# Own rows read by VectorE through a register; own and last output tiles in homes beside the ring; the query's norm applied behind its product

**Trace summary.** How to read it: one execution, slowest core, us unless ns; L and a number is a source line. 1 busy time by engine, 2 the same in 40 slices (tenths; PEclk the granted TensorE clock), 3 DMA queues, 4 the chain that set the end, 5 groups by cost and what they waited for, 6 DMA issues and landing times.

```text
span 955.9 us, 16263 instructions; the slowest of 8 cores (949.1 to 955.9 us)
## 1 busy us (share of the span) xinstructions
PE 781.7 (82%) x6570; PEld 700.9 (73%) x6570; DVE 689.8 (72%) x1178; ACT 476.0 (50%) x814; POOL 120.2 (13%) x131
## 2 busy tenths in 40 slices
PE   4999999999999999999999999999987994500000
PEld 3877699999999998768899999999976653100000
DVE  3695468877878889954547888888876653587677
ACT  4565457655556667974647655555643432100000
POOL 0000000000000006200000000000051001077760
PEclk9999999999999999998999999999999998755555
DMA  8552255555555554253037555555566437189994
GB/s 267 186 187 100 67 175 175 180 191 184 188 188 183 192 170 141 89 160 105 1 104 240 179 190 186 186 189 182 194 202 210 185 135 257 55 275 327 316 336 157
DMA packets 48314, 172.85 MB, mean 181 GB/s; under 512 B 5520, under 2 KB 6928, under 8 KB 47984
## 3 DMA queue, kind: packets, MB, share of 16 engines
q1 hardware_dynamic: 36672, 129.93, 40.6%
q0 software_dynamic: 10800, 39.33, 12.7%
q10 hardware_dynamic: 768, 2.57, 1.1%
HBM read 170.62 MB, written 0.13 MB: 179 GB/s over the span
## 4 chain that ended last, share of the span: by engine, by line
PE 70%; DVE 9%; POOL 8%; DMA 6%; issue 4%; ACT 3%; POOLq 0%; DVEq 0%; SPq 0%; ACTq 0%
PE ps L583 10%; PE ps L585 10%; PE ps L584 9%; POOL arena L1932 7%; PE ps L613 6%; PE ps L611 6%; PE ps L612 6%; PE ps L1319 3%; PE ps L823 2%; DMA arena<-peer_v,ids 2%; DVE ring_lo L568 2%; DMA early<-stream 2%; DMA ring<-stream 2%; PE ps L630 1%; PE ps L1071 1%
## 5 line engine op out<-in xcount | busy, mean ns | idle before, releaser
L583 PE MATMUL ps<-ffn_x_hi,ffn_hi 128*128 128x256 f32 x672 | 188.6, 281 | 0.0
L585 PE MATMUL ps<-ffn_x_hi,ring_lo 128*128 128x256 f32 x672 | 188.3, 280 | 0.0
L584 PE MATMUL ps<-ffn_x_lo,ffn_hi 128*128 128x256 f32 x672 | 187.2, 279 | 0.0
L568 DVE TENSOR_TENSOR ring_lo<-ring,ffn_hi 128x1024 fp32r<-128x1024 f32 x132 | 160.2, 1217 | 3.3 <-ACT ffn_hi L561 3.1
L561 ACT ACTIVATE ffn_hi<-ring 128x1024 fp32r<-128x1024 f32 x132 | 138.9, 1055 | 36.0 <-PE ps L613 29.9
L583 PEld LDWEIGHTS ps<-ffn_x_hi,ffn_hi 128*128 128x128 f32 x672 | 126.0, 188 | 0.1
L584 PEld LDWEIGHTS ps<-ffn_x_lo,ffn_hi 128*128 128x128 f32 x672 | 126.0, 187 | 0.0
L585 PEld LDWEIGHTS ps<-ffn_x_hi,ring_lo 128*128 128x128 f32 x672 | 125.8, 187 | 0.0
L1415 PE MATMUL ps<-xT,cst 128*32 128x256 f32 x16 | 1.9, 634 | 122.0 <-DVE xT L2658 122.0
L613 PE MATMUL ps<-hT_hi,ring_lo 128*128 128x256 f32 x352 | 98.9, 281 | 0.0
L612 PE MATMUL ps<-hT_lo,ffn_hi 128*128 128x256 f32 x352 | 98.6, 280 | 0.0
(11 more groups left out here) (592 smaller groups left out, 1983.1 us busy)
## 6 DMA issues: line engine op xcount, KB each, us to landing
ring<-stream SPq DMA_DIRECT2D x241, 512.0 KB, 3.5
arena<-stream POOLq DMA_DIRECT2D x8, 512.0 KB, 9.2
prm<-params SPq DMA_DIRECT2D x1, 1060.0 KB, 14.5
xT<-x_in ACTq DMA_DIRECT2D x2, 512.0 KB, 8.8
arena<-keys ACTq DMA_DIRECT2D x1, 1024.0 KB, 9.9
early<-stream POOLq DMA_DIRECT2D x2, 512.0 KB, 17.4
cst<-consts SPq DMA_DIRECT2D x1, 969.0 KB, 17.6
arena<-arena SPq DMA_DIRECT2D x4, 128.0 KB, 2.4
```

What stands on the lines that cost most here:

```text
L568: nc.vector.tensor_tensor(ring_lo[:, n % RING, :], ring[:, n % RING, :], W_HI[name][tile % HI].bitcast(F32), ALU.subtract).then_inc(lo_ok, 1)
L583: nc.tensor.matmul(ps[:, bank, 0:width], w_hi[:, c, :], x_hi[:, c, :], start=(c == 0), stop=False)
L584: nc.tensor.matmul(ps[:, bank, 0:width], w_hi[:, c, :], x_lo[:, c, :], start=False, stop=False)
L585: last = nc.tensor.matmul(ps[:, bank, 0:width], w_lo[:, c, :], x_hi[:, c, :], start=False, stop=(c == KC - 1))
```

**Timings so far.**

- device time, median of 3: 958.89 us (958.64 to 961.4)
- profiled execution, its own time: 957.81 us
- span of its slowest core (core 0): 955.9 us
- span of all cores: 949.1 to 955.9 us, mean granted clock 0.916 to 0.922
- PE, DVE, ACT, POOL busy: 82%, 72%, 50%, 13% of the span
- TensorE idle, 700 to 752 us of the span: 10.2 of 52 us
- DMA share and rate, 752 to 770, 770 to 791 us: 0.53 and 193 GB/s, 0.35 and 126 GB/s
- DMA share and rate, 796 to 822 us: 0.75 and 253 GB/s
- DMA share and rate, 836 to 926 us: 0.96 and 310 GB/s
- last `in` tile used by TensorE: 791.7 us
- VectorE: first MAX8, first 16 ids of a partition: 826.33 us, 835.4 us
- VectorE: MAX8, FIND_INDEX8, 256-element tensor operation: 0.33, 0.33, 0.42 us
- `ring_lo` split, 128x1024, mean of 132: 1.217 us

**Reference program.**

```python
def second_block(x, ...):
    h_res = concat([meta, x])                       # 16 meta rows + 256 tokens
    hn = rmsnorm(h_res, norm_mix); z = hn @ w_in    # q, k, v, o gate, fq, fk, fv, ...
    y_m = _mlstm(...); y_f = _forgetting_attention(...)
    h_res = (h_res + concat([y_m, y_f]) @ w_out)[:, N_META:]
    return h_res + _peer(rmsnorm(h_res, norm_ffn), ...)

def _peer(x, w_query, sub_keys, u_emb, v_emb):      # 8 heads, 2 x 128 keys, 16 experts a head
    scores = einsum((x @ w_query), sub_keys)
    val, idx = top_k(scores, 16)                    # per half
    cand = val[0][:, None] + val[1][None, :]
    top_s, pos = top_k(cand, 16); ids = cand_id[pos]; gate = softmax(top_s)
    act = gelu(einsum(u_emb[ids], x))
    return einsum(gate * act, v_emb[ids])
```

**Patch.** The own rows are now slices of `xT`, `mix_x_hi` + `mix_x_lo`, `r_long` and `r_rows` at an offset that VectorE loads into a register; GpSimd's mask products and VectorE's are gone. The five tiles `q0` to `q3` and `fq0` leave the ring and are loaded into the five early homes. These homes get their `peer_q` tiles once `fq0` is used; two more `peer_q` tiles go into `xT`, six late ones as before. The last two output tiles go into `xsn` and `xgain`. TensorE turns the un-normalised rows for the query product, and the norm scales the product. The ids come in fours of 8, and the last 4 `peer_v` rows and the residual are added by TensorE; the two halves of the output are copied and stored by VectorE and ScalarE.

```diff
-AHEAD_FREE, AHEAD_LATE = 5, 6
-MIX_ORDER = ("in0 in1 in2 in3 in4 q0 q1 in5 q2 q3 in6 fq0 fq1 in7 fq2 fq3 "
-             "in8 og0 in9 og1 in10 og2 in11 og3 in12 in13 in14 in15").split()
+PE_LAST = 4
+AHEAD_FREE, AHEAD_X, AHEAD_LATE = 5, 2, 6
+MIX_ORDER = "in0 in1 in2 in3 in4 in5 in6 fq1 in7 fq2 fq3 in8 og0 in9 og1 in10 og2 in11 og3 in12 in13 in14 in15".split()
+OWN_ORDER = "q0 q1 q2 q3 fq0".split()
+OUT_RING = 6
...
 # SyncE, the stream
+                if n == mixed_at("in8"):
+                    sp.wait_ge(sums_done, 6)
+                    for i, home in enumerate(out_home):
+                        sp.dma_start(home, stream[plan["out_ahead"][0] + i]).then_inc(once_in, 16)
...
 # TensorE
-            pe.wait_ge(own_ok, OWN_Y)
+            pe.wait_ge(xn_ok, OWN_Y)
...
-            pe.wait_ge(xsn_ok, 1)
             for c in range(KC):
-                last = nc.tensor.transpose(ps[:, 6, c * OWN:(c + 1) * OWN], xsn[0:OWN, c * P:(c + 1) * P], ident[0:OWN, 0:OWN])
+                if c == 0:
+                    pe.wait_ge(res_ok, 1)
+                if c == KC // 2:
+                    pe.wait_ge(own_in, 1)
+                last = nc.tensor.transpose(ps[:, 6, c * OWN:(c + 1) * OWN], x_own[0:OWN, c * P:(c + 1) * P], ident[0:OWN, 0:OWN])
...
+                if k == 5:
+                    pe.wait_ge(xsn_ok, 1)
+                    nc.tensor.matmul(ps[:, 2, 0:1], con("spread")[0:OWN, :], colw[0:OWN, PRSTD:PRSTD + 1], start=True, stop=True).then_inc(pq_done, 1)
...
-            pe.wait_ge(used, 4 * PK)
+            pe.wait_ge(fin_ok, 1)
+            for i in range(PE_LAST):
+                n = 4 * PK - PE_LAST + i
+                pe.wait_ge(rows_in[n % GRING], 16 * (n // GRING + 1))
+                for s in range(HPC):
+                    last = nc.tensor.matmul(strip(3, s, QUARTER), foldv[:, i, :], gathered[:, n % GRING, quarter(s)], start=False,
+                                            stop=(i == PE_LAST - 1), tile_position=(0, s * OWN))
+                if i == PE_LAST - 2:
+                    pe.wait_ge(used, 4 * PK - PE_LAST)
+                    fold(0)
+                    fold(1)
...
 # GpSimd
             for i in range(AHEAD_FREE):
+                pool.dma_start(ahead[i], stream[plan["own_ahead"][0] + i]).then_inc(ahead_in, 16)
+            pool.wait_ge(xn_ok, OWN_X)
+            pool.wait_ge(small_done, GH + 3)
+            pool.wait_ge(ahead_in, 16 * AHEAD_FREE)
+            for i in range(AHEAD_FREE, AHEAD_FREE + AHEAD_X):
                 pool.dma_start(ahead[i], stream[n_tiles + i]).then_inc(ahead_in, 16)
-            plink(nc.gpsimd.tensor_tensor(chosen, blocks, bcast(sel.unsqueeze(1).unsqueeze(3), KC, NCORE, OWN), ALU.mult))
...
+            pool.wait_ge(pq_done, FQ0_DONE)
+            for i in range(AHEAD_FREE):
+                pool.dma_start(ahead[i], stream[n_tiles + i]).then_inc(ahead_in, 16)
...
-                if n < 2 * PK and n % PK == 0:
-                    pool.wait_ge(ids_ok, n // PK + 1)
+                if n < 2 * PK and n % 8 == 0:
+                    pool.wait_ge(ids_ok, n // 8 + 1)
...
 # VectorE
+            dve.wait_ge(late_in, 32)
+            first_own = nc.vector.value_load(owt[0:1, oplan["first"][0]:oplan["first"][0] + 1].bitcast(I32), min_val=0, max_val=SEQ - OWN)
...
+            own_cols = bass.ds(first_own + (META - CONVP), OWNC)
+            nc.vector.tensor_tensor(ysel, xT[:, :, bass.ds(first_own, OWN)], bcast(par("g_final").unsqueeze(2), KC, OWN), ALU.mult)
+            nc.vector.tensor_tensor(xo[:, :, :], mix_x_hi[:, :, own_cols].bitcast(F32), mix_x_lo[:, :, own_cols].bitcast(F32), ALU.add).then_inc(xn_ok, 1)
...
-            split_lo(dve, "mix_in", 8)
-            dve.wait_ge(tile_done, mixed_at("q3") + 1)
+            dve.wait_ge(pq_done, Q_DONE)
             for h in range(2):
                 last = nc.vector.tensor_copy(qrow[2 * OWN * h:2 * OWN * h + OWNC, :], q_half(6, h))
             last.then_inc(qrow_ok, 1)
+            split_lo(dve, "mix_in", 8)
...
-            for e in range(2 * PK):
+            for e in range(2 * PK - PE_LAST):
```

More of the change, by code:

```diff
@@ L21 @@
 U32 = mybir.dt.uint32
+I32 = mybir.dt.int32
 ACT = mybir.ActivationFunctionType
@@ L109, in stream_plan @@
     add("ffn1", 3 * FT)
-    add("mix", len(MIX_ORDER)), add("mix_o", 8)
+    add("mix", len(MIX_ORDER)), add("mix_o", OUT_RING)
     add("peer_q", 2 * KC - AHEAD)
     plan["peer_ahead"] = (at, AHEAD)
+    plan["out_ahead"] = (at + AHEAD, KC - OUT_RING)
+    plan["own_ahead"] = (at + AHEAD + KC - OUT_RING, len(OWN_ORDER))
     return plan, at
@@ L190, in own_plan @@
     plan, at = {}, 0
-    for name, width in (("sel", NCORE), ("mine", SEQ), ("before", L2)):
+    for name, width in (("first", 1), ("mine", SEQ), ("before", L2)):
         plan[name] = (at, width)
@@ L202, in own_tables @@
     token = core * OWN + np.arange(P) % OWN
-    for name, a in (("sel", np.tile(np.arange(NCORE) == core, (P, 1))), ("mine", np.arange(SEQ)[None, :] == token[:, None]),
+    first = np.full((P, 1), core * OWN, np.int32).view(np.float32)
+    for name, a in (("first", first), ("mine", np.arange(SEQ)[None, :] == token[:, None]),
                     ("before", np.where(np.arange(L2)[None, :] <= META + token[:, None], 0.0, NEG))):
@@ L360, in build @@
         ahead += [over("ahead_hT", [P, D], "hT_pad", 0, F32)[:, :]]
+        x_flat = xT[:, :, :].rearrange("p a b -> p (a b)")
+        ahead += [x_flat[:, i * D:(i + 1) * D] for i in range(AHEAD_X)]
         ahead += [arena[:, mix_at + i * D:mix_at + (i + 1) * D] for i in range(4)]
@@ L363, in build @@
         assert len(ahead) == AHEAD
+        own_home = dict(zip(OWN_ORDER, ahead))
+        out_home = [xsn, xgain]
         tile_done = sem("tile_done")
@@ L679, in build @@
         res_ok, xsn_ok = sem("res_ok"), sem("xsn_ok")
-        sc_done, sc_ok, gsub_ok, gexp_ok, ids_ok, used, gelu_ok, fold_done, fin_ok, out_sem = (sem(n) for n in (
-            "sc_done", "sc_ok", "gsub_ok", "gexp_ok", "ids_ok", "used", "gelu_ok", "fold_done", "fin_ok", "out_sem"))
+        sc_done, sc_ok, gsub_ok, gates_ok, ids_ok, used, own_in, fold_done, fin_ok, out_sem = (sem(n) for n in (
+            "sc_done", "sc_ok", "gsub_ok", "gates_ok", "ids_ok", "used", "own_in", "fold_done", "fin_ok", "out_sem"))
         rows_in = [sem(f"rows_in{s}") for s in range(GRING)]
@@ L687, in build @@
         FM2 = GH * 3 + 1 + 4 + 12
-        sel, mine, before = (owt[:, oplan[n][0]:sum(oplan[n])] for n in ("sel", "mine", "before"))
+        mine, before = (owt[:, oplan[n][0]:sum(oplan[n])] for n in ("mine", "before"))
         NEGM, MT, CT, EM, DEN, RDEN, SS, VAR, SD, RSTD, NMAX, FDEN, FRDEN = 0, 1, 2, 4, 5, 6, 7, 8, 9, 10, 12, 14, 16
+        PSCALE = 31
+        ROWS0, META_ROWS = 2, 3
         PSS, PVAR, PSD, PRSTD, GMAX, GSUM, GREC, GFQK = 20, 21, 22, 23, 24, 26, 28, 30
-        W_GAIN, XN_META, OWN_X = 2, 3, 4
-        RAW, OWN_Y, OG = 11, 17, 18
+        W_GAIN, XN_META, XO_SUM, OWN_X, OWN_Y = 2, 3, 4, 5, 6
+        Q_DONE, FQ0_DONE, OUT_DONE, SCALE_DONE, PQ_DONE = 1, 2, 3, 4, 5
+        QROW, QCOLS, FQROW, PROW, QHT = 1, 2, 3, 4, 5
         def col(c, n=1):
@@ L733, in _ @@
                             sp.dma_start(sh[64:128, b, :, r, 0:SEQ - 1], cr[64 * r:64 * r + 64, b, :, 1:SEQ]).then_inc(shift_in, 16)
-            for half in range(2):
-                sp.wait_ge(fin_ok, 2 * half + 2)
-                sp.dma_start(out[:, half * 512:(half + 1) * 512], x_rep[0:OWN, half * 512:(half + 1) * 512]).then_inc(out_sem, 16)
+            sp.wait_ge(fin_ok, 2)
+            sp.dma_start(out[:, 0:512], x_rep[0:OWN, 0:512]).then_inc(out_sem, 16)
             sp.wait_ge(out_sem, 32)
@@ L1154, in own_tile @@
             def own_tile(label):
+                if label in own_home:
+                    pe.wait_ge(ahead_in, 16 * AHEAD_FREE)
+                    return v3(own_home[label], 512)
                 n = mixed_at(label)
@@ L1166, in own_q @@
                                                 start=(k == 0 and c == 0), stop=(k == 3 and c == 1), tile_position=(0, 2 * OWN * h))
-                last.then_inc(tile_done, 1)
+                if k == 3:
+                    last.then_inc(pq_done, 1)
             def own_fq(k):
@@ L1175, in own_fq @@
                                                 start=(k == 0 and c == 0), stop=(k == 3 and c == 1), tile_position=(0, b * OWN))
-                last.then_inc(tile_done, 1)
+                last.then_inc(pq_done if k == 0 else tile_done, 1)
             def own_og(k):
@@ L1301, in between, with meta_rows @@
                     turn(FS_BANK[t], flogv[:, t, :]).then_inc(fpt_done, 1)
[L1303 to L1309, removed]
+            def meta_rows(k, w_hi, w_lo):
                 for i, w in enumerate((w_hi, w_lo)):
@@ L1315, in _ @@
                     last.then_inc(mine_done, 1)
+            pe.wait_ge(r_ok, 9)
+            pe.wait_ge(fm_free, fmc["pe"] - 1)
+            for k in range(KC):
+                n = at("mix_in", KC + k)
```

(129 more changed lines are left out.)

113 lines of the change are left out of this document (36 added, 77 removed).

**Estimate beforehand.** From 700 us on, TensorE with short waits (to 792 us), the query tiles' load (to 814) and the gathers' transfers (to 949) bound the kernel; 6 + 4.5 + 2.3 + 2.5 = 15.3 us gives 943.5 us, between 936 and 952.

**Effect.** Run time went down by 1.1%.

The changed kernel takes 949.44 us (median of 4, the lowest 947.95) where the kernel before takes 958.76 us beside it: ratio 0.9893, 95% interval 0.9862 to 0.9924, a gain of 9.3 us by the medians and 10.3 us by the ratio. Some runs had one die disturbed and are left out of the ratios. Times of different chips are compared by their ratio to the kernel before.

A forecast was written before the change was run, and what follows sets the result against it.

The forecast's parts named there:

- The mixer: Stretch up to 792 us, bound by TensorE with short waits: two waits go, counted as 6 us since early refills may slow the ring.
- a 2.6 us wait: In the mixer, TensorE's wait for a VectorE split stretched beside GpSimd's mask products; claimed to go with those products.
- a 4.9 us wait: In the mixer, TensorE's wait for the query rows' copy; claimed to go, with q tiles home early and the copy before a split.
- the 3.39 us split: In the mixer, VectorE's operation stretched beside GpSimd's mask products, 3.39 us against a mean of 1.217 us.
- the other side: Register load and slices stall VectorE, seven GpSimd-queue loads near 750 us take the ring's share: 963 us; chance slower 0.04.
- The load of the query tiles: Stretch up to 814 us: with four fewer tiles left, the transfer still ends last, 4 to 6 us earlier; 4.5 us taken.
- the 13 tiles of before: Query tile load from 791.7 us: some 13 tiles came in 22 us, 1.7 us each; now four fewer are left.
- The norm behind the product: At the query product: moving the norm behind it gains nothing, as the transfer still ends last.
- Ids by eights: Before the gathers: first ids after 8 candidates instead of 16, about 2.3 us; an earlier start is an earlier end.
- The tail: At the end: VectorE's last row, the fold and four additions become four products and two copies a side, 2.5 us less.

**Why the prediction was right in direction and too large in size.**

The change made the kernel 9.3 us faster (958.76 to 949.44 us, ratio 0.9893, 0.9862 to 0.9924). The forecast was 943.5 us, 15.3 us faster, in a range of 936 to 952 us: the time lies in the range, at 0.6 of the forecast gain. The gain, by stages in the median of the cores: the last `in` tile (the weights of keys, values and gates, the end of the mixer) is used 2.5 us earlier, the query tiles are at home 2.7 us sooner behind it, the first gather is issued 2.9 us sooner behind the candidates, and 2.5 us are saved between the first gather and the end; 0.4 us are lost in the query product. The main cause of what is missing is one new wait: the five query tiles that refill the early homes, buffers beside the ring, share the DMA engines with the ring through which the other weight tiles come. With nothing but these refills issued 17.5 us later, the ratio is 0.9835 and the last `in` tile is used 6.2 us earlier. By its ratio that kernel gains 15.8 us on the kernel before. That this is so near the forecast 15.3 us is partly luck, as its mixer gives 8.7 us and its load and product together 2.0 us, where 6 and 4.5 us were forecast.

**The mixer, forecast 6 us, measured 2.5 us: the largest miss.** The step was that a 2.6 us wait and a 4.9 us wait go away, less 1.5 us for refills that may slow the ring. The two waits went. The 2.6 us wait ended with a VectorE operation that took 3.61 us, from 699.99 to 703.60 us, where its like take 0.48 us; it ended 0.3 us after GpSimd's product of 699.56 to 703.32 us. The forecast named the 3.39 us split behind it, which was stretched in the same way and takes 1.23 us without GpSimd's products. The Trainium skill, page "SBUF — State Buffer", section "SBUF: two separate sides", says that the pair of ports which a GpSimd operation and a VectorE operation with two SBUF inputs share is locked for a whole instruction and the other blocks; these rows agree. But the refills were priced far too low: 1.5 us were counted, and moving them later was worth 6.2 us in the mixer. The five were issued on GpSimd's queue from 732 us on, took up to 19 us to land, and the DMA engines were full from 740 to 748 us (0.98, 315 GB/s). A ring tile issued at 735.56 us stood 9.66 us on the chain, and VectorE, which works in order, had the copy of the `fq` rows behind that tile's split: TensorE waited 6.5 us. So the wait moved by one set of own rows: in the kernel before it was the query copy behind a split that waited for a tile, and it became the `fq` copy behind a split that waited for a tile. With the refills late the ring tile took 5.25 us on the chain and the wait was 2.1 us. The Trainium skill, page "DMA: Bandwidth & Descriptors", section "Queues, rings and completion order", says that a DMA engine goes round the queues that have work, packet by packet. By that, a load on another queue takes its part at once; the ring tile at 9.66 us with the refills and at 5.25 us without them agrees. The forecast named seven tile loads on GpSimd's queue, together near 750 us, as the strongest way to the other side, at a price of 10 us or more. What came were five at 732 us and a wait of 6.5 us; the two query tiles and the two output tiles issued from 717 us on had landed by 731 us.

**The load of the query tiles, forecast 4.5 us, measured 2.7 us, and 2.3 us with the product behind it.** That the transfers end last there was right: with two of the six late tiles left out the product starts 4.2 us earlier, and with the transposes held back 2.9 us for the norm it starts no later. The size was off because the 13 tiles of before had not all come when its product started. On the slowest core 0.87 MB, 1.7 tiles, were moved under the product, on the eight cores 0.3 to 0.95 MB; in the changed kernel all nine tiles came ahead of it and nothing under it. So about 11.3 tiles in 21.9 us stand against 9 tiles in 18.6 us: 2.3 fewer, not four. The product itself is slower by 0.4 us in the median. On the slowest core TensorE waits 9.0 us for tiles, and the granted clock of the first 4.5 us of the product is 0.51, against 0.64 in those of the kernel before.

**The norm behind the product, forecast nothing: right.** With TensorE's transposes waiting for the norm again the ratio is 0.9879 (0.9846 to 0.9911), that of the full change.

**Ids by eights, forecast 2.3 us, measured 2.9 us.** The path from the first search for candidates to the first gather is 9.5 us before and 6.6 us after on every core. With the gathers waiting for 16 ids again the ratio rises to 0.9932, 3.7 us, for a first gather 3.5 us later. That an earlier start is an earlier end held: the DMA share is 0.99 in the gathers.

**The tail, forecast 2.5 us, measured 2.0 us in the median and 1.5 us on the slowest core.** This is counted from the last data that the DMA engines moved to the end, 7.55 us before and 5.6 us after. The whole stretch from the first gather to the end is 2.5 us shorter in the median but only 0.5 us on the slowest core, since the gathers themselves differ by up to 8 us among the cores of one kernel. With the fold of the two accumulators behind the first instead of the third of the four rows, the tail was 1 us shorter again, and the time did not show it.

**The other side, forecast 963 us at a chance of 0.04.** Its first half did not come: the register's load and the slices cost nothing that shows, 0.45 us for an operation that reads both its inputs through the register. Its second half, loads that take the ring's share, is the new wait above. What GpSimd's missing products and the early query tiles are each worth was not tried by itself.

**What to carry to other kernels.**

Tiles that leave a ring are not free: their homes have to be filled again, and where the refills go out together they stand in the ring's way. Before the freed wait is booked, ask at which time the DMA engines have room (here 0.44 of their share was used from 760 to 789 us) and issue the refills there. An engine that works in order turns a late tile into a wait of whatever stands behind its split, so look at what is queued behind it after the change and not only before. And where a load bounds a stage, count the bytes that must have come before the waiting work starts, not the list of tiles: some may still come under that work.

**What the runs showed of the hardware.**

- A ring tile of 512 KB, 3.5 us from issue to landing in the median of the kernel before, stands 9.66 us on the chain when five others of its size were issued in the 3.6 us before it, and 5.25 us when those are issued later.
- Two fewer tiles of 512 KB, with eight cores loading at once, bring the end of the load forward by 4.2 us: 2.1 us a tile, 250 GB/s a core.
- VectorE operations with two or three inputs in SBUF take 3.61 and 3.39 us beside GpSimd's products, and 0.48 and 1.23 us without them.
- A VectorE addition of 128x280 whose two inputs lie at an offset in a register takes 0.45 us, and one at fixed addresses 0.44 us.
- TensorE's granted clock is 0.51 in the 4.5 us behind its 9.0 us wait and 1.00 in the next 5.4 us. A pair of its products of 512 columns takes 1.07 us there and 0.60 us later. These are the 1.2 and the 2.4 GHz level:

```profile
807.50:812.00 4.50, 4.42 (x24) 1.13 (x24) 0.00 (x0) 0.00 (x0) 0.00 (x0) 0.51 0.00 0
812.00:817.40 5.40, 5.23 (x50) 1.50 (x42) 0.19 (x2) 0.00 (x0) 0.00 (x0) 1.00 0.01 3
```
